# Expert gate and up weights fetched in two halves, each requested when TensorE has passed that half of the buffer's last use

## What was changed

Gate and up are each fetched by two requests instead of one: the first takes columns 0 to 1023 of a partition's 2048 (chunks 0 to 3), the second columns 1024 to 2047 (chunks 4 to 7). A partition's run in memory goes from 8 KB to 4 KB in each request. The first halves wait for a new semaphore, `gu_half`, that TensorE raises after chunk 3 of `gate_up`; the second halves wait for `gu` as before. TensorE still waits for all gate and up weights of both experts before its first matmul. The down weights are fetched as before. The overflow branch uses the same function.

```diff
@@ -198,7 +198,7 @@
-    "xe", "share", "gu", "th", "hid_a", "hid", "hid_t", "hidT",
+    "xe", "share", "gu_half", "gu", "th", "hid_a", "hid", "hid_t", "hidT",
@@ -568,11 +568,13 @@
                         i = b % NSLOT
                         if part == "gu":
-                            if b >= NSLOT:
-                                sp.wait_ge(S["gu"], (b - NSLOT) // 2 + 1)
-                            for k, name in enumerate(("moe_w_gate", "moe_w_up")):
-                                src = A[name][bass.ds(l, 1), bass.ds(e, 1)].rearrange("l e (p k) n -> (l e p) (k n)", k=KC)
-                                sp.dma_start(ew[i][:, 2048 * k:2048 * (k + 1)], src).then_inc(S[f"egu{i}"], 16)
+                            for half in range(2):
+                                if b >= NSLOT:
+                                    sp.wait_ge(S["gu" if half else "gu_half"], (b - NSLOT) // 2 + 1)
+                                for k, name in enumerate(("moe_w_gate", "moe_w_up")):
+                                    src = A[name][bass.ds(l, 1), bass.ds(e, 1)].rearrange("l e (p k) n -> (l e p) (k n)", k=KC)
+                                    part_ = slice(1024 * half, 1024 * half + 1024)
+                                    sp.dma_start(ew[i][:, 2048 * k:2048 * (k + 1)][:, part_], src[:, part_]).then_inc(S[f"egu{i}"], 16)
@@ -984,13 +986,15 @@
-                            pe.wait_ge(S[f"egu{b % NSLOT}"], 32 * (b // NSLOT + 1))
+                            pe.wait_ge(S[f"egu{b % NSLOT}"], 64 * (b // NSLOT + 1))
...
                         for c in range(KC):
                             for x in range(2):
                                 lo = 2 * CAP * h + CAP * x
                                 m = pe.matmul(psA[lo:lo + CAP, :], xe[:, h, x, c, :], w[x][:, :, c, :],
                                               start=(c == 0), stop=(c == KC - 1))
+                            if c == KC // 2 - 1:
+                                m.then_inc(S["gu_half"], 1)
                         m.then_inc(S["gu"], 1)
```

## What the kernel has to compute

```python
D_MODEL, SEQ, DEPTH = 1024, 256, 2
MOE_N_EXPERTS, MOE_TOPK, MOE_D_EXPERT = 64, 2, 256

def expert_block(args):
    tok, e = args
    xt = xf[tok]
    return (jax.nn.silu(xt @ w_gate[e]) * (xt @ w_up[e])) @ w_down[e]

y = lax.map(expert_block, (row_tok.reshape(n_blocks, MOE_ROW_BLOCK), blk_expert)).reshape(rows, D)
out = jnp.zeros((T, D), x.dtype).at[row_tok].add(y * row_w[:, None].astype(y.dtype))

for l in range(DEPTH):
    ...
    h = h + merged @ w_out[l]
    h = h + hier_moe(rms_norm(h, ffn_norm[l]), ...)
```

## Baseline

| | |
|---|---|
| time, median of 3 (lowest to highest) | 1628.98 us (1628.55 to 1629.82) |
| time of the profiled execution | 1629.42 us |
| its span | 1627.6 us |
| TensorE (PE) busy | 1437.4 us (88%) |
| VectorE, ScalarE busy | 546.0 us, 414.6 us |
| moved by DMA | 488.96 MB in 107,800 packets, mean 300 GB/s |
| matmuls of gate and up (L992) | 2048, 478.1 us busy, 70.9 us idle before them |
| matmuls of down (L1025) | 1024, 232.1 us busy, 1.5 us idle before them |

### Profiler output for the unedited kernel

How to read it: one execution, slowest core, us unless ns; L and a number is a source line. 1 busy time by engine, 2 the same in 40 slices (tenths; PEclk the granted TensorE clock), 3 DMA queues, 4 the chain that set the end, 5 groups by cost and what they waited for, 6 DMA issues and landing times. The chain is left out here.

```text
span 1627.6 us, 17523 instructions
## 1 busy us (share of the span) xinstructions
PE 1437.4 (88%) x6370; PEld 723.2 (44%) x6370; DVE 546.0 (34%) x1008; ACT 414.6 (25%) x807; POOL 7.4 (0%) x20
## 2 busy tenths in 40 slices
PE   5986999899989888899669869998999899889886
PEld 4964876642222222222269658757322222222221
DVE  4462775742111111111144546667311111111111
ACT  4452553211111111111044436432211111111111
POOL 0000000000000000000000000000000000000000
PEclk9998999989999999999879989998999999999997
DMA  6544324599999999999445343337999999999991
GB/s 201 185 156 155 104 104 155 227 387 420 421 420 420 421 421 420 421 420 420 184 130 201 121 155 104 121 142 303 391 421 421 421 420 421 420 421 420 421 420 80
DMA packets 107800, 488.96 MB, mean 300 GB/s; under 512 B 14561, under 2 KB 35121, under 8 KB 58546
## 3 DMA queue, kind: packets, MB, share of 16 engines
q1 hardware_dynamic: 107698, 487.65, 75.0%
HBM read 486.57 MB, written 1.05 MB: 300 GB/s over the span
## 5 line engine op out<-in xcount | busy, mean ns | idle before, releaser
L992 PE MATMUL psA<-ew,xe 128*32 128x512 f32 x2048 | 478.1, 625 | 70.9 <-DMA ew<-in_moe_w_up 63.5
L992 PEld LDWEIGHTS psA<-ew,xe 128*32 128x32 f32 x2048 | 140.1, 114 | 406.4 <-issue 402.5
L1025 PE MATMUL psT<-ew,ptb 128*32 128x512 f32 x1024 | 232.1, 595 | 1.5 <-ACT ptb L1274 1.5
L1791 DVE SCALAR_TENSOR_TENSOR ptb<-ptb,psA 64x256 f32<-64x256 f32 x64 | 26.8, 419 | 478.1 <-ACT ptb L1268 478.1
L1380 DVE TENSOR_TENSOR a_lo<-ring,a_hi 128x2048 fp32r<-128x2048 f32 (+2 forms) x56 | 119.7, 2162 | 118.9 <-ACT a_hi L1099 118.9
L1803 DVE COPY ysb<-psT 64x512 f32<-64x512 f32 x64 | 44.1, 689 | 288.3 <-PE psT L1025 288.3
L1268 ACT ACTIVATE ptb<-psA 64x256 f32<-64x256 f32 x64 | 24.2, 378 | 437.2 <-PE psA L992 437.2
L1025 PEld LDWEIGHTS psT<-ew,ptb 128*32 128x32 f32 x1024 | 54.1, 110 | 167.5 <-issue 165.4
L1038 PE MATMUL psG<-ysb,share 128*128 128x512 f32 x256 | 126.4, 617 | 1.8 <-DVE ysb L1803 1.8
L1282 ACT ACTIVATE ysb<-psT 64x512 f32<-64x512 f32 x64 | 37.8, 591 | 326.2 <-PE psT L1025 326.2
L1099 ACT ACTIVATE a_hi<-ring 128x2048 fp32r<-128x2048 f32 (+2 forms) x56 | 99.7, 1805 | 51.6 <-DMA ring<-in_w_gate 31.0
(11 more groups left out here) (278 smaller groups left out, 1285.4 us busy)
## 6 DMA issues: line engine op xcount, KB each, us to landing
ew<-in_moe_w_gate SPq DMA_DIRECT2D x128, 1024.0 KB, 26.2
ew<-in_moe_w_up SPq DMA_DIRECT2D x128, 1024.0 KB, 26.6
ew<-in_moe_w_down SPq DMA_DIRECT2D x128, 1024.0 KB, 26.7
ring<-in_w_gate SPq DMA_DIRECT2D x32, 1024.0 KB, 5.4
ring<-in_w_in SPq DMA_DIRECT2D x20, 884.0 KB, 4.8
ring<-in_w_branch SPq DMA_DIRECT2D x8, 1024.0 KB, 5.0
ring<-in_w_out SPq DMA_DIRECT2D x8, 1024.0 KB, 10.4
ring<-in_nsa_w_k SPq DMA_DIRECT2D x4, 1024.0 KB, 5.4
```

The lines of the kernel that those rows point to most:

```text
L992: m = pe.matmul(psA[lo:lo + CAP, :], xe[:, h, x, c, :], w[x][:, :, c, :], start=(c == 0), stop=(c == KC - 1))
L1025: m = pe.matmul(psY[lo:lo + CAP, f, :], hidT[:, h, j, CAP * x:CAP * (x + 1)], w[x][:, j, 512 * f:512 * f + 512], start=(j == 0), stop=(j = ...
L1791: STT(out=th[a], in0=th[a], scalar=1.0, in1=psA[a, 0:DE], op0=ALU.add, op1=ALU.mult)\
```

## Expected

The prediction took the DMA engines, with a full queue in the expert stage, to bound the kernel. +16.6 us for 4 KB packets, -5 for the closed holes and about +2.5 for completions gave 14 us slower: 1643 us, range 1627 to 1656.

## Timing with the edit

The edit cost 0.95% of the run time.

The changed kernel takes 1644.26 us (1639.46 to 1645.84, four runs) against 1628.76 us before: a ratio of 1.0095, 95% interval 1.0067 to 1.0122, so 15.5 us slower. The profiled execution took 1645.84 us with a span of 1644.0 us, 16.4 us more than before.

The account below looks back on a forecast made before the run.

Parts of the forecast that it names:

- DMA sets the pace, and an earlier request cannot bring the transfers in earlier where the queue is full: Expert stage, 550 to 650 us: DMA share 1.01 at 421 GB/s, so the stage ends with the sum of the transfers.
- Packets of 4 KB cost 0.067 us per MB of gate and up, 16.6 us in both layers, by the number of packets: Gate and up loads behind the hole: 122 more packets per MB, 247 MB per layer, 16.6 us more over both layers.
- the loads of w_out: Gauge for packet cost: 2 KB runs at about 388 GB/s against 421 for 8 KB, 0.202 us more per MB.
- The rival of the forecast: w_out slow from strided source; 4 KB runs also move 421 GB/s: 1624 us; chance of faster by over 0.2%: 0.13.
- The hole behind the first six experts closes and gives 5 us: Engines dry from 349.4 to 351.8 us; earlier first-half requests gain about 2.5 us per layer, 5 us in all.
- The completions of the added requests cost 0 to 8 us: Expert stage: extra completions of 236 more requests add an unknown, estimated at 0 to 8 us.
- the sum: Whole kernel: +16.6 - 5 + about 2.5, so 14 us slower, about 1643 us.

## Afterwards

### Why the prediction was right, and where its terms were off

The main cause: with runs of 4 KB per partition instead of 8 KB, the DMA engines, which set the end of the expert stage, move 413 GB/s instead of 421 at the same full share. With the packet length changed alone (one request with two runs of 4 KB per partition, nothing earlier) the kernel took 1641.41 us against 1628.6 before, and from 460 to 760 us it moved 123.74 MB, as the change did with 123.72, against 125.98 before. "Stage" below is the time from the start of a layer's first gate_up (the gate and up matmuls of a pair of experts) to the start of its last one: 436.13 and 436.18 us before, 443.31 and 443.99 us with the change.

**DMA sets the pace, and an earlier request cannot bring the transfers in earlier where the queue is full: right.** The engines' share was 1.01 before and 1.02 after, and TensorE's wait for the up weights grew from 63.5 to 75.7 us. With both halves requested late the full stretches stayed at 412 to 413 GB/s, so the early requests neither help nor harm there.

**Packets of 4 KB cost 0.067 us per MB of gate and up, 16.6 us in both layers, by the number of packets: right, in its rule and its size.** Measured are 0.065 us per MB (0.043 us per MB of all weights, two thirds of which are gate and up). The forecast took 59 experts of each layer behind the hole, where six of 64 are fetched before it and 58 are left; that is 0.3 us. From the sixth expert on, a layer's 59 experts bring 185.6 MB of gate, up and down. They take 185.6 / 0.4124 = 450.0 us instead of 185.6 / 0.4199 = 442.0 (0.4124 and 0.4199 MB per us are 123.72 and 125.98 MB in 300 us), so 8.0 us per layer and 16.1 in all. With the packet length changed alone the stages grew by 8.3 and 8.1 us. Runs of 2 KB in one request took 1676.69 us; the stages grew 3.1 times as much for three times the extra packets. So the loads of w_out, with 2 KB runs at 388 GB/s, were a fair gauge. The rival of the forecast, that 4 KB runs cost nothing and only the strided source made w_out slow, did not come true. The Trainium skill (DMA: Bandwidth & Descriptors, "Why small descriptors are slow (HBM only)") names a fixed overhead of about 3 cycles for each packet inside a DMA engine. The trace agrees that the cost is fixed per packet. With the 850 MHz that the same page gives for the fabric, 3 cycles are 3.5 ns, an estimate; measured are 8.5 ns (4 KB) and 9.1 ns (2 KB) for each extra packet on its engine, and the measurement decides.

**The hole behind the first six experts closes and gives 5 us: it closed, but the term was too large.** The hole is the 2.5 us in which the engines ran dry. From 350 to 351 us the rate went from 0 to 397 GB/s. With both halves requested late it fell there again, to 246 and then 119 GB/s; that kernel took 1647.85 us, so the early requests gave 3.6 us, and 3.7 us of the two stages together. With the early halves at the first refill alone, and 8 KB runs elsewhere, the trace shows the hole filled and the stages of the same length as before, 436.15 and 436.21 us, because from 353 to 360 us the engines ran at 351 GB/s instead of 425. The median of that kernel was 2.7 us lower, so the worth of the closed hole lies between nothing and 4 us, and its size stays open.

**The completions of the added requests cost 0 to 8 us: they cost nothing with a full queue, but the small requests cost something where the queue is short.** No row stood behind the 2.5 us that the sum took for them. One request or two for the same 4 KB packets moved the same bytes in 300 us. But two late requests took 1647.85 us where one took 1641.41. Of these 6.4 us, 2.4 are in the two stages (445.58 and 445.44 us against 444.40 and 444.27): from 353 to 360 us of the first layer, behind the hole, the two late requests moved 342 GB/s and the one request 411, which is 0.48 MB or 1.2 us. The first gate_up started 1.1 us later and a last one took 1.7 us more at the lower clock; no run ties these two to the requests, and the rest is not in the traces. The same is seen ahead of the stage, while the first five experts' weights come in: from 325 to 330 us the change moved 365 GB/s, one request with the same packets 412, the kernel before 424. These are the three lines, in this order; the last figures are the granted clock, the share and the GB/s:

```profile
325.00:330.00 5.00, 4.49 (x24) 4.04 (x25) 4.70 (x10) 0.00 (x0) 0.00 (x0) 0.50 0.99 365
325.00:330.00 5.00, 4.49 (x25) 3.95 (x25) 4.75 (x12) 0.00 (x0) 0.00 (x0) 0.50 1.02 412
325.00:330.00 5.00, 4.27 (x23) 3.88 (x24) 4.51 (x11) 0.00 (x0) 0.00 (x0) 0.50 1.01 424
```

The sum thus held 2.5 us for the added requests and 2.4 us were measured, but for another reason: that the two agree is luck.

**The sum, 14 us slower and 1643 us, against 15.5 us and 1644.26.** In the two stages together, from kernel to kernel: +16.4 for the shorter packets alone, +2.4 for two late requests instead of one, -3.7 for requesting the first halves early. That is 15.0 us, the growth of the stages. The sum had +16.6, +2.5 and -5. One term was not in it: behind the last gate_up of each layer TensorE waits for no further gate and up weights, so its length counts, and it takes 7.06 us at full clock, but 8.6 to 10.0 us when part of it runs at the lower level. Between the two profiled executions this adds 1.5 us (10.02 and 8.76 us with the change against 8.67 and 8.62), which makes the 16.4 us between their spans. It can move the end by up to 3 us a layer, and may be a part of why the executions of one kernel lie 1.5 to 6.6 us apart; only one of each was profiled, so this is not shown.

### What to carry to other kernels

Where the profile shows the DMA engines at a share of 1 over a long stage, look first at what makes each packet longer: here cutting the run from 8 KB to 4 KB for two thirds of the bytes cost 8 us per 186 MB, and to 2 KB about 26. An earlier request pays only where the engines run dry, and here a hole of 2.5 us was worth less than its length when small requests filled it. Split requests only there, and by the free dimension: split over the partitions, the same requests took this kernel to 2392.55 us. If a buffer must be given back in halves, check that the halves still give each partition the same long run.

### What the runs showed of the hardware that was not expected

- Requests over 64 partitions were disastrous for this DMA-bound stage: two such requests for each 1 MiB of gate and up, one over either half of the partitions, moved 216 to 272 GB/s at a share of 1.01 to 1.02, and the kernel took 2392.55 us.
- The busy share of the DMA engines does not tell their rate: 351, 365 and 425 GB/s all stood at 0.99 to 1.02. Requests of 512 KB ran at 342 to 365 GB/s in stretches where few of them were queued, and at 412 to 414 GB/s, mixed with 1 MiB requests, once the queue was deep. That the short queue is the reason is argued and not shown: no run changed the length of the queue alone.
- The time of a request on SyncE did not go by its own runs. In the kernel with one request of two 4 KB runs per partition a gate request took 0.56 us, against 0.33 before, and with four runs of 2 KB also 0.56. But the down request of the same kernel, one 8 KB run per partition as ever, took 0.55 us, against 0.38 before. What makes them longer was not tried. Timeline of SyncE in the kernel with two runs of 4 KB per request, and the down request before:

```profile
339.49 0.56 SPq L576 DMA_DIRECT2D ew<-in_moe_w_gate  x1
340.14 0.56 SPq L576 DMA_DIRECT2D ew<-in_moe_w_up  x1
340.80 0.55 SPq L581 DMA_DIRECT2D ew<-in_moe_w_down  x1
...
341.18 0.38 SPq L580 DMA_DIRECT2D ew<-in_moe_w_down  x1
```
